# Router, gain rows, waits and the last norm's products, rearranged in a two-block transformer kernel

## The chip, the cores and the metric

One core of one Trainium2 chip. The metric is the device time of the kernel in microseconds, the median of several runs. All data is float32; 256 tokens of width 1024.

## The reference, cut to what matters

```python
# first block: pool + neighbourhood attention, then a mixture of 16 experts, then a gated embedding
x = x + jnp.concatenate([y_pool, y_attn], axis=-1) @ w_out[i]
x = x + expert_choice_ffn(rms_norm(x, norm_ffn[i]), w_router[i], w_gate[i], w_up[i], w_down[i])
g = jax.nn.sigmoid(rms_norm(x, norm_ple[i]) @ w_ple_gate[i])
e = rms_norm(p[i] @ w_ple_proj[i], norm_ple_post[i])
x = x + g * e

def expert_choice_ffn(h, w_router, w_gate, w_up, w_down):
    cap = EC_CAPACITY * S // N_EXPERTS                       # 32 tokens for each expert
    aff = jax.nn.softmax(jnp.einsum('bsd,de->bse', h, w_router).astype(jnp.float32), axis=-1)
    gates, idx = lax.top_k(aff.transpose(0, 2, 1), cap)
    xe = h[bidx, idx]
    ...
    return jnp.zeros_like(h).at[bidx, idx].add(ye * gates[..., None].astype(h.dtype))

# second block: x = x + rmsnorm(mixed branches, g_post_mix); then x = x + rmsnorm(ffn, g_post_ffn)
def rmsnorm(x, g):
    y = xf * lax.rsqrt(jnp.mean(xf * xf, axis=-1, keepdims=True) + EPS)
    return (y * g.astype(jnp.float32)).astype(x.dtype)
```

## The kernel before

The tokens lie in two tiles of 128 partitions (t = 0, 1), and all weights stream from HBM through a ring of slots of 2 MB each that SyncE refills when TensorE has left one. The first block's attention is followed by the router, which picks 32 tokens for each of 16 experts; each expert then needs its 12 slots of weights, one expert after the other. The router is a chain over TensorE, VectorE and ScalarE: logits, softmax, transpose, four rounds of the eight largest, running count, transpose, one-hot selection matrices. Between its steps TensorE runs matmuls without a use (`idle`), and so it counts as busy there. The second block projects and compresses keys and values, runs four groups of heads in a loop (`group`), merges the branches, and ends in a feed-forward layer whose products are made from seven block products (sums of blocks on VectorE). Behind the last product come the totals, the squares (ScalarE), the root (GpSimd), and the scaling, gain and residual (VectorE).

Of the kernel before, what the change touches and what calls it, by code (L numbers as in the profile page):

```python
# [227 lines left out]
def two_blocks(nc, a, out):  # L228
    ctx = ExitStack()
    with ctx:  # L230
# [93 lines left out]
        lgq = gT  # L324
# [91 lines left out]
        ysF = gains[:, 0:D]  # L416
        tT = turned_T[:, KC * T:KC * T + 4 * 512].rearrange("p (q k t) -> p q k t", q=4, k=4)
# [20 lines left out]
        vA_sb, idle_in = sem("vA_sb"), sem("idle_in")  # L438
# [42 lines left out]
        def _(sp):  # L481
# [30 lines left out]
            def expert(e, slots, order=range(12)):  # L512

                for n in order:
                    s = slots[n]
                    if s == 8:
                        sp.wait_ge(maxA, 2 * PAIRS)
                    if s == 9:
                        sp.wait_ge(poolY_ps, PAIRS)
                    if s == 7:  # L520
                        sp.wait_ge(route_ps, 2)
                    r.load(s, strip_of(s, e, n))
# [86 lines left out]
        def _(g_):  # L609
# [49 lines left out]

            def post(base):  # L660

                for t in range(NT):
                    n, col = 26 + 4 * base + 2 * t, 12 + 2 * base + t
                    g_.wait_ge(y_sq, 4 * base + 2 * t + 2)
                    chain(g_.tensor_scalar(stat[:, col:col + 1], sq[:, n:n + 1], sq[:, n + 1:n + 2], EPS, ALU.add, ALU.add))  # L665
                    rooted(col)
                    if base == 0:
                        tile_rooted(5, t, 22 + 2 * t)
# [6 lines left out]
        def _(act):  # L675
            chain = Chain(act, act_chain)
            act.dma_start(consts[:, 0:P], a["consts"][:, 0:P]).then_inc(in_ident, 16)
            act.dma_start(vecs[:, :], a["vecs"]).then_inc(in_ident, 16)
# [75 lines left out]
            act.wait_ge(route_sb, 2)  # L754
# [31 lines left out]
            for c, n in enumerate(("norm_ple_post", "g_post_mix_2", "g_post_ffn_2")):  # L786
                act.dma_start(grows[:, c, :], a[n][0].partition_broadcast(P)).then_inc(in_rows, 16)
            act.dma_start(hgrow, a["ml_head_g_2"][0].partition_broadcast(P)).then_inc(in_rows, 16)
# [38 lines left out]
            for t in range(NT):  # L827
                for h in range(2):
                    act.wait_ge(x3_done, 2 * t + h + 1)
                    half_squares(4, x, t, h)  # L830

# [146 lines left out]
        def _(pe):  # L978
# [33 lines left out]
            pe.wait_ge(idle_in, 1)  # L1012
            idle(6, sA[:, 0, 0, :])
            pe.wait_ge(in_ident, 32)
# [112 lines left out]
            def logits(t):  # L1127
                for k in range(KC):
                    c = k % 4
                    if c == 0:  # L1130
                        pe.wait_ge(hT_done, 5 + 2 * t + k // 4)
                    ins = mm(bank[5][32 * c:32 * c + 32, t * P:(t + 1) * P], wr[:, k, :], hT[:, k, t * P:(t + 1) * P],
                             k < 4, k >= 4)
                return ins
# [12 lines left out]
            pe.wait_ge(route_sb, 1)  # L1147
            for t in range(NT):
                ins = mm(bank[4][:, t * 16:t * 16 + 16], lgq[:, t * P:(t + 1) * P], const("fold"))
            ins.then_inc(route_ps, 1)  # L1150
            idle(5, ident)
            pe.wait_ge(route_sb, 3)
# [4 lines left out]
            pe.wait_ge(route_sb, 4)  # L1157
            for t in range(NT):
                ins = pe.transpose(bank[6][:, t * 16:t * 16 + 16], cumT[:, t * P:(t + 1) * P], ident[0:EXPERTS, 0:EXPERTS])
# [12 lines left out]
            def gather(e, sel):  # L1172

                if sel is sele:
                    pe.wait_ge(sele_sb, e)
                for t in range(NT):
                    for c in range(4):
                        ins = mm(bank[3][32 * c:32 * c + 32, 0:256], sel[:, t, 0, :], xn[:, t, c * 256:(c + 1) * 256],
                                 t == 0, t == NT - 1)
                ins.then_inc(xe_ps, 1)  # L1180
                for t in range(NT):
                    for c in range(4):
                        ins = mm(bank[2][32 * c:32 * c + 32, t * P:(t + 1) * P], sel[:, t, 1, :], ident)
                ins.then_inc(gt_ps, 1)
# [72 lines left out]
            pe.wait_ge(sel_done, 2)  # L1257
# [123 lines left out]
            for t in range(NT):  # L1381
# [8 lines left out]
                for g in range(GROUPS):  # L1390
# [9 lines left out]
                    if t == 1 and g == 0:  # L1400
                        pe.wait_ge(ga_th, 1)
                        for m in range(2):
                            ins = mm(bank[5][0:4, m * T:(m + 1) * T], const("both")[:, 48 + 4 * m:52 + 4 * m], gaT)
                        ins.then_inc(if_ps, 1)
                        for u in range(NT):
                            ins = mm(bank[4][:, T + u * 56:T + u * 56 + 56], gaT[:, u * P:(u + 1) * P], const("both"))
                        ins.then_inc(ga_ps, 1)
            pe.wait_ge(pe_sb, 1)
            pe.wait_ge(kvc_sb, 2)
            r.arrived(2, 1)  # L1410
# [10 lines left out]
            def conv(m, ks=range(KC)):  # L1421

                for k in ks:
                    ins = mm(bank[7 - m][:, T:2 * T], tstrip[0][:, k, m * P:(m + 1) * P], hT[:, k, :], k == 0, k == KC - 1)
                return ins

            r.arrived(0, 1)
            for m in range(2):
                ins = conv(m)
            ins.then_inc(proj_ps, 1)  # L1430
# [16 lines left out]
            pe.wait_ge(st_sb, 2)  # L1447
            pe.wait_ge(kc_sb, 2)
# [48 lines left out]
            def group(g, more):  # L1497
# [9 lines left out]
                pe.nop(nofuse=True)  # L1507
                mm(bank[7][:, T:2 * T], const("ones", 4), negMd[:, bass.ds(g * T, T)]).then_inc(d_ps, 1)
# [8 lines left out]
                pe.nop(nofuse=True)  # L1517
                scores(g, 0)
# [192 lines left out]
            def ff_down(n):  # L1711
# [6 lines left out]
                for q, (l, rr) in enumerate(((a[0][0], w[:, 0, 0]), (a[0][1], w[:, 1, 0]), (ss[:, 1], tt[:, 1]),  # L1718
# [9 lines left out]
                    if q == 6 or n == HALF - 1 and q in (1, 3, 4, 5):  # L1728
                        ins.then_inc(ffo_ps, 1)
# [30 lines left out]
        def _(dve):  # L1760
# [42 lines left out]
            dve.memset(sA[:, 0, 0, :], 1.0).then_inc(idle_in, 1)  # L1803
            dve.wait_ge(in_ident, 32)
# [57 lines left out]
            dve.tensor_copy(lgq, bank[5][:, 0:T]).then_inc(route_sb, 1)  # L1862
            dve.wait_ge(route_ps, 2)
# [7 lines left out]
            dve.wait_ge(route_ps, 3)  # L1871
            chain(dve.tensor_copy(affT, bank[5][0:EXPERTS, 0:T]))
            for it in range(CAP // 8):

                chain(dve.max(m8, affT))
                chain(dve.match_replace(affT, m8, affT, -1.0))
            chain(dve.tensor_scalar(selT, affT, 0.0, None, ALU.is_lt))
            chain(dve.tensor_tensor_scan(cumT, onesT, selT, 0.0, ALU.mult, ALU.add))
            dve.tensor_tensor(cumT, cumT, selT, ALU.mult).then_inc(route_sb, 1)
            dve.wait_ge(route_ps, 4)  # L1880
            chain(dve.tensor_copy(posT, bank[6][:, 0:32].rearrange("p (t e) -> p t e", t=NT)))
            def select(first, n):

                e = slice(first, first + n)
                for t in range(NT):
                    pos = posT[:, t, e].unsqueeze(2).broadcast_to([P, n, CAP])
                    aff = lgE[:, t, e].unsqueeze(2).broadcast_to([P, n, CAP])
                    place = const("iota1").unsqueeze(1).broadcast_to([P, n, CAP])
                    chain(dve.tensor_tensor(selall[:, e, t, 0, :], pos, place, ALU.is_equal))
                    dve.tensor_tensor(selall[:, e, t, 1, :], selall[:, e, t, 0, :], aff, ALU.mult).then_inc(sel_done, 1)  # L1890
# [43 lines left out]
            dve.wait_ge(in_rows, 16 * 4)  # L1934
# [340 lines left out]
            def post(base, scale):  # L2275

                for t in range(NT):
                    c = 12 + 2 * base + t
                    dve.wait_ge(rs_done, 19 + t if base else 15 + 2 * t)
                    for h in range(2):  # L2280
                        o = slice(h * 512, (h + 1) * 512)
                        y = yF[:, t, h, :] if base else bank[2 * t + h]
                        chain(dve.scalar_tensor_tensor(out=ysF[:, o], in0=y, scalar=rst[:, c:c + 1],  # L2283
                                                       in1=grows[:, 1 + base, o], op0=ALU.mult, op1=ALU.mult))
                        dve.scalar_tensor_tensor(out=x[:, t, o], in0=ysF[:, o], scalar=scale, in1=x[:, t, o],  # L2285
                                                 op0=ALU.mult, op1=ALU.add).then_inc(x4_done, 1)
                    if not base:
                        tile_normed(5, x, xF, t)
                        tile_gained(5, 4, t)

            sums_in(1, 1)
            post(0, 0.5)
# [62 lines left out]
            total(v2F, bank[2], v3F)  # L2355
            total(v3F, bank[3], v2F)
            dve.wait_ge(ffo_ps, HALF + 2)
            total(yF[:, 0, 1, :], bank[4], v3F, ff_h)
            dve.wait_ge(ffo_ps, HALF + 3)
            total(v2F, bank[5], v2F)  # L2360
            total(yF[:, 1, 1, :], bank[3], v2F, ff_h)
            dve.wait_ge(ffo_ps, HALF + 4)
            total(yF[:, 1, 0, :], bank[6], v2F, ff_h)
            post(1, 1.0)
# [122 lines left out]
```

## Time and profile before

| what | value |
|---|---|
| time, median of 3 runs | 1666.66 us (1666.62 to 1672.29) |
| profiled execution: time, span | 1666.4 us, 1664.6 us |
| busy: PE, DVE, ACT, POOL | 81%, 31%, 11%, 2% of the span |
| PE idle ahead of expert matmuls, waiting for their weights | 248.8 us |
| DMA: 60 to 70, 100 to 110 us | 249, 0 GB/s |
| DMA from 140 to 160 us, and in most of the stretch up to about 1000 us | 429 GB/s, about 430 GB/s |
| queue q10 (ScalarE's transfers) | 3.10 MB, 0.5% of the 16 engines' time |
| last TensorE matmul, last VectorE operation, end | about 1655.1, 1662.2, 1664.6 us |

The span is the part of the execution that the trace covers. PE is TensorE's matmul, PEld its weight load, DVE is VectorE, ACT ScalarE, POOL GpSimd, and a name with a q (SPq, ACTq) is the issue of a transfer. The busy share of PE holds the matmuls without a use, so an engine that is busy ahead of the experts need not be at work there.

### The profile page before, as it was taken

How to read it: one execution, taken by the hardware profiler on the slowest of the kernel's cores; microseconds unless marked ns; L12 is line 12 of the kernel's file. 1: busy time of each engine (PE TensorE's matmuls, PEld its weight loads, DVE VectorE, ACT ScalarE, POOL GpSimd, SP SyncE). 2: the span in 40 equal slices, each digit the busy share in tenths (PEclk: the TensorE clock that was granted, in tenths of full speed). 3: DMA queues.
4: the chain of work that ended last, by engine and by line, in shares of the span. 5: the costliest groups of instructions: out<-in, count | busy, mean ns of one | idle time of the engine just before them, and what ended most of it. 6: DMA issues, size and time to landing. Idle time of an engine off the chain costs nothing. (4 is left out here: it accounts for less than half of the span.)

```text
span 1664.6 us, 21143 instructions
## 1 busy us (share of the span) xinstructions
PE 1346.3 (81%) x8808; PEld 777.4 (47%) x8808; DVE 512.6 (31%) x1055; ACT 188.5 (11%) x496; POOL 39.2 (2%) x104
## 2 busy tenths in 40 slices
PE   9998566666667656765666679999999999999997
PEld 5553121121113111311122123688888999599953
DVE  3432011011101101100110110445555664467875
ACT  2320010000000000000000000214443000100000
POOL 1100000000000000000000000000000000000000
PEclk9999797788779878988888899999999999999999
DMA  9668999999999999999999999613342442444332
GB/s 401 267 252 363 430 428 434 428 431 430 434 426 434 429 430 436 430 429 430 433 430 428 433 430 427 289 67 115 117 167 87 177 179 75 195 153 152 126 142 85
DMA packets 30621, 517.98 MB, mean 311 GB/s; under 512 B 3425, under 2 KB 4449, under 8 KB 7137
## 3 DMA queue, kind: packets, MB, share of 16 engines
q1 hardware_dynamic: 28640, 514.01, 73.9%
q10 hardware_dynamic: 1920, 3.10, 0.5%
q8 instruction: 46, 0.75, 0.2%
q14 instruction: 15, 0.11, 0.0%
HBM read 515.53 MB, written 1.05 MB: 310 GB/s over the span
## 5 line engine op out<-in xcount | busy, mean ns | idle before, releaser
L982 PE MATMUL ps<-ring,scr 128*32 128x512 f32 (+2 forms) x3130 | 472.6, 731 | 254.3 <-DMA ring<-in_experts 248.8
L982 PEld LDWEIGHTS ps<-ring,scr 128*32 128x32 f32 (+1 forms) x3130 | 121.9, 132 | 579.9 <-issue 296.0
L982 PE MATMUL ps<-turned_T,ring 128*128 128x128 f32 (+1 forms) x1760 | 245.2, 299 | 1.8 <-DVE scr L2057 1.0
L982 PEld LDWEIGHTS ps<-turned_T,ring 128*128 128x128 f32 x1760 | 227.4, 192 | 15.3 <-issue 5.5
L982 PE MATMUL ps<-scr 128*128 128x128 f32 (+10 forms) x876 | 163.4, 381 | 16.9 <-DVE scr L1916 12.2
L982 PEld LDWEIGHTS ps<-scr 128*128 128x128 f32 (+4 forms) x876 | 92.7, 178 | 82.4 <-issue 43.9
L982 PE MATMUL ps<-ring,turned_T 128*128 128x128 f32 (+3 forms) x512 | 128.9, 410 | 0.3 <-DMA ring<-in_w_in 0.2
L1909 DVE SCALAR_TENSOR_TENSOR scr<-scr,ps 128x512 f32<-128x512 f32 x16 | 11.0, 687 | 302.2 <-PE ps L982 302.2
L982 PEld LDWEIGHTS ps<-ring,turned_T 128*128 128x128 f32 x512 | 82.1, 191 | 44.3 <-issue 32.0
L1919 DVE TENSOR_TENSOR x<-x,ps 128x512 f32<-128x512 f32 x60 | 41.2, 687 | 194.9 <-PE ps L982 194.9
L1907 DVE SCALAR_TENSOR_TENSOR scr<-scr,ps 128x512 f32<-128x512 f32 x16 | 11.0, 687 | 224.5 <-ACT scr L770 224.5
L772 ACT ACTIVATE scr<-ps 128x512 f32<-128x512 f32 x16 | 9.6, 597 | 336.7 <-PE ps L1212 336.7
L982 PE MATMUL ps<-scr,ring 128*128 128x128 f32 (+1 forms) x448 | 46.4, 284 | 0.7 <-issue 0.7
L982 PEld LDWEIGHTS ps<-scr,ring 128*128 128x128 f32 (+1 forms) x448 | 45.1, 195 | 1.3 <-issue 1.3
L2311 DVE TENSOR_TENSOR xn<-xn,ps 128x256 f32<-128x256 f32 (+1 forms) x73 | 30.6, 431 | 24.9 <-PE ps L982 23.5
L982 PE MATMUL ps<-turned_T,later 128*128 128x128 f32 x320 | 36.5, 275 | 0.0
L982 PEld LDWEIGHTS ps<-turned_T,later 128*128 128x128 f32 x320 | 36.1, 192 | 0.0
L770 ACT ACTIVATE scr<-ps 128x512 f32<-128x512 f32 x16 | 9.6, 597 | 227.8 <-PE ps L982 227.8
L982 PE MATMUL ps<-scr,turned_T 128*128 128x256 f32 (+1 forms) x96 | 28.6, 454 | 2.0 <-DVE turned_T L1795 1.1
L982 PE MATMUL ps<-later,ring 128*128 128x256 f32 x128 | 28.3, 379 | 0.0
L2186 DVE TENSOR_TENSOR scr<-scr,ps 128x256 f32<-128x256 f32 x56 | 23.6, 421 | 15.0 <-PE ps L982 13.3
L982 PE MATMUL ps<-ring,xn 128*128 128x512 f32 x64 | 27.6, 592 | 0.0
(309 smaller groups left out, 1028.7 us busy)
## 6 DMA issues: line engine op xcount, KB each, us to landing
ring<-in_experts SPq DMA_DIRECT2D x69, 4096.0 KB, 23.3
ring<-in_experts SPq DMA_DIRECT2D x50, 2048.0 KB, 22.0
ring<-in_w_ffn_in SPq DMA_DIRECT2D x11, 2048.0 KB, 7.8
ring<-in_w_merge SPq DMA_DIRECT2D x10, 2048.0 KB, 7.8
ring<-in_w_ffn_down SPq DMA_DIRECT2D x11, 1024.0 KB, 4.8
ring<-in_w_out SPq DMA_DIRECT2D x4, 2048.0 KB, 25.6
ring<-in_w_ml SPq DMA_DIRECT2D x4, 2048.0 KB, 7.7
ring<-in_w_nsa SPq DMA_DIRECT2D x4, 2048.0 KB, 7.8
```

Source lines behind the costliest of these rows:

```text
L770: act.activation(thE, bank[0], ACT.Tanh, scale=0.5).then_inc(gate_th, 1)
L772: act.activation(hTe.rearrange("p c n -> p (c n)"), bank[2], ACT.Copy).then_inc(ht_sb, 1)
L982: return pe.matmul(o, l, rr, start=start, stop=stop)
L1907: chain(dve.scalar_tensor_tensor(out=thE, in0=thE, scalar=1.0, in1=bank[0], op0=ALU.add, op1=ALU.mult))
L1909: dve.scalar_tensor_tensor(out=hE, in0=thE, scalar=0.5, in1=bank[1], op0=ALU.mult, op1=ALU.mult)\
L1919: dve.tensor_tensor(x[:, t, h * 512:(h + 1) * 512], x[:, t, h * 512:(h + 1) * 512], bank[(6, 4)[t] + h], ALU.add).then_inc(x_acc, 1)
L2186: ins = dve.tensor_tensor(o, p, q, ALU.add)
L2311: ins = dve.tensor_tensor(o, p, q, ALU.add)
```

## The change

- Router: the logits come out of TensorE with tokens on partitions (the normed, turned tokens are the weights operand, the router the moving one, 16 columns); the copy and the fold behind them go. The first of the eight-largest rounds reads PSUM. The selection and its running count are turned separately and multiplied behind the transpose. The 0/1 matrices of the first two experts are made first, and expert 0 starts on them; the scaled ones follow.
- Rows: two of three rows of gains and the heads' row are loaded after the first block instead of after the second expert.
- Waits and vectors: TensorE's first transposes no longer wait for the vectors; half of the first convolution product moves ahead of the compression; the waits for the gates' state and the compressed keys move from ahead of the group loop into it.
- Product: in the last norm, GpSimd multiplies the first token tile by the row of gains, ahead of the root; VectorE does the same for the second tile. One operation per half then does root and residual.

```diff
             def logits(t):
                 for k in range(KC):
-                    c = k % 4
-                    if c == 0:
+                    if k % 4 == 0:
                         pe.wait_ge(hT_done, 5 + 2 * t + k // 4)
-                    ins = mm(bank[5][32 * c:32 * c + 32, t * P:(t + 1) * P], wr[:, k, :], hT[:, k, t * P:(t + 1) * P],
-                             k < 4, k >= 4)
+                    ins = mm(bank[4][:, t * EXPERTS:(t + 1) * EXPERTS], hT[:, k, t * P:(t + 1) * P], wr[:, k, 0:EXPERTS],
+                             k == 0, k == KC - 1)
...
-            pe.wait_ge(route_sb, 1)
-            for t in range(NT):
-                ins = mm(bank[4][:, t * 16:t * 16 + 16], lgq[:, t * P:(t + 1) * P], const("fold"))
-            ins.then_inc(route_ps, 1)
...
-            pe.wait_ge(route_sb, 4)
-            for t in range(NT):
-                ins = pe.transpose(bank[6][:, t * 16:t * 16 + 16], cumT[:, t * P:(t + 1) * P], ident[0:EXPERTS, 0:EXPERTS])
+            for n, row in enumerate((selT, cumT)):
+                pe.wait_ge(route_sb, 3 + n)
+                for t in range(NT):
+                    ins = pe.transpose(bank[6][:, (2 * n + t) * EXPERTS:(2 * n + t + 1) * EXPERTS], row[:, t * P:(t + 1) * P],
+                                       ident[0:EXPERTS, 0:EXPERTS])
...
             dve.wait_ge(route_ps, 1)
-            dve.tensor_copy(lgq, bank[5][:, 0:T]).then_inc(route_sb, 1)
...
-            chain(dve.tensor_copy(affT, bank[5][0:EXPERTS, 0:T]))
...
-            chain(dve.tensor_tensor_scan(cumT, onesT, selT, 0.0, ALU.mult, ALU.add))
-            dve.tensor_tensor(cumT, cumT, selT, ALU.mult).then_inc(route_sb, 1)
+            dve.tensor_tensor_scan(cumT, onesT, selT, 0.0, ALU.mult, ALU.add).then_inc(route_sb, 1)
...
             chain(dve.tensor_copy(posT, bank[6][:, 0:32].rearrange("p (t e) -> p t e", t=NT)))
+            chain(dve.tensor_tensor(posT, posT, bank[6][:, 32:64].rearrange("p (t e) -> p t e", t=NT), ALU.mult))
...
-            pe.wait_ge(sel_done, 2)
+            pe.wait_ge(sel_done, 1)
             pe.wait_ge(xn_done, 4)
             expert(0, FIRST_SLOTS, selall[:, 0], True)
...
-            for c, n in enumerate(("norm_ple_post", "g_post_mix_2", "g_post_ffn_2")):
-                act.dma_start(grows[:, c, :], a[n][0].partition_broadcast(P)).then_inc(in_rows, 16)
-            act.dma_start(hgrow, a["ml_head_g_2"][0].partition_broadcast(P)).then_inc(in_rows, 16)
+            act.dma_start(grows[:, 0, :], a["norm_ple_post"][0].partition_broadcast(P)).then_inc(in_rows, 16)
...
                     half_squares(4, x, t, h)
+            act.dma_start(hgrow, a["ml_head_g_2"][0].partition_broadcast(P)).then_inc(in_rows, 16)
+            for c, n in enumerate(("g_post_mix_2", "g_post_ffn_2")):
+                act.dma_start(grows[:, 1 + c, :], a[n][0].partition_broadcast(P)).then_inc(in_rows, 16)
...
+            r.arrived(2, 1)
+            r.arrived(0, 1)
+            pe.wait_ge(kvc_sb, 1)
+            conv(1)
             pe.wait_ge(pe_sb, 1)
             pe.wait_ge(kvc_sb, 2)
-            r.arrived(2, 1)
...
-            pe.wait_ge(st_sb, 2)
-            pe.wait_ge(kc_sb, 2)
...
+            def gained_row(n, t, h):
+
+                o = slice(h * 512, (h + 1) * 512)
+                g_.wait_ge(ff_h, 2 * FF_STEPS + n + 1)
+                g_.tensor_tensor(zF[t][:, o], yF[:, t, h, :], grows[:, 2, o], ALU.mult).then_inc(staged, 1)
...
+            def finished(t, h):
+
+                o = slice(h * 512, (h + 1) * 512)
+                dve.scalar_tensor_tensor(out=x[:, t, o], in0=zF[t][:, o], scalar=rst[:, 14 + t:15 + t], in1=x[:, t, o],
+                                         op0=ALU.mult, op1=ALU.add).then_inc(x4_done, 1)
+
+            dve.wait_ge(rs_done, 19)
+            for h in range(2):
+                dve.wait_ge(staged, 7 * GROUPS + h + 1)
+                finished(0, h)
+            dve.wait_ge(ff_h, 2 * FF_STEPS + 4)
+            for h in range(2):
+                o = slice(h * 512, (h + 1) * 512)
+                chain(dve.tensor_tensor(zF[1][:, o], yF[:, 1, h, :], grows[:, 2, o], ALU.mult))
+            dve.wait_ge(rs_done, 20)
+            for h in range(2):
+                finished(1, h)
```

## Rows read from the trace of the kernel before

**Rows 1.** Timeline, router: start us, us, engine, line, op, out<-in, count [idle before <-releaser].

```profile
117.75 0.43 PE L982 MATMUL ps<-turned_T,small 128*32 128x128 f32 x8 [0.43 <-DVE turned_T L1795]
118.25 0.42 DVE L1862 COPY scr<-ps 128x256 f32<-128x256 f32 x1 [0.55 <-PE ps L982]
118.72 0.62 PE L982 MATMUL ps<-consts,scr 128*128 128x16 f32 x4 [0.55 <-DVE scr L1862]
...
121.51 0.41 DVE L1872 COPY scr<-ps 16x256 f32<-16x256 f32 x1 [0.48 <-PE ps L1154]
...
126.82 0.41 DVE L1879 TENSOR_TENSOR scr<-scr 16x256 f32<-16x256 f32 x1
```

**Rows 2.** Page, groups: busy, mean ns of one | idle before, releaser.

```profile
L982 PE MATMUL ps<-ring,scr 128*32 128x512 f32 (+2 forms) x3130 | 472.6, 731 | 254.3 <-DMA ring<-in_experts 248.8
...
L982 PE MATMUL ps<-turned_T,ring 128*128 128x128 f32 (+1 forms) x1760 | 245.2, 299 | 1.8 <-DVE scr L2057 1.0
```

**Rows 3.** Timeline of the tail.

```profile
1656.52 0.75 DVE L2283 SCALAR_TENSOR_TENSOR gains<-scr,rst,gains 128x512 f32<-128x512 f32 x1
...
1661.47 0.69 DVE L2285 SCALAR_TENSOR_TENSOR x<-gains,x 128x512 f32<-128x512 f32 x1
```

More of the change, by code:

```diff
@@ L323, in two_blocks @@
         gT = B(T)
-        lgq = gT
         ysb = B(D)
@@ L416, in two_blocks @@
         ysF = gains[:, 0:D]
+        zF = [ysF, xn_flat[:, D:2 * D]]
         tT = turned_T[:, KC * T:KC * T + 4 * 512].rearrange("p (q k t) -> p q k t", q=4, k=4)
@@ L437, in two_blocks @@
             sem(n) for n in ("sA_ps", "maxA", "expA", "pA", "ptA_ps", "ptA_sb", "oA_ps", "yA_attn"))
-        vA_sb, idle_in = sem("vA_sb"), sem("idle_in")
+        vA_sb, in_vecs = sem("vA_sb"), sem("in_vecs")
         out1_ps, x1_done, mkv_ps, mkv_sb = sem("out1_ps"), sem("x1_done"), sem("mkv_ps"), sem("mkv_sb")
@@ L520, in expert @@
                     if s == 7:
-                        sp.wait_ge(route_ps, 2)
+                        sp.wait_ge(route_ps, 1)
                     r.load(s, strip_of(s, e, n))
@@ L663, in post @@
                     n, col = 26 + 4 * base + 2 * t, 12 + 2 * base + t
+                    if base and t == 0:
+                        gained_row(0, 0, 0)
+                        gained_row(1, 0, 1)
                     g_.wait_ge(y_sq, 4 * base + 2 * t + 2)
@@ L677, in _ @@
             act.dma_start(consts[:, 0:P], a["consts"][:, 0:P]).then_inc(in_ident, 16)
-            act.dma_start(vecs[:, :], a["vecs"]).then_inc(in_ident, 16)
+            act.dma_start(vecs[:, :], a["vecs"]).then_inc(in_vecs, 16)
             act.dma_start(consts[:, P:NCONST], a["consts"][:, P:NCONST]).then_inc(in_tables, 16)
@@ L752, in _ @@
                     half_squares(2, x, t, h)
-            act.wait_ge(route_sb, 2)
+            act.wait_ge(route_sb, 1)
             for t in range(NT):
@@ L1010, in idle @@
                     mm(o[:, 0:a.shape[1]], a[:, 0:P], a)
-            pe.wait_ge(idle_in, 1)
+            pe.wait_ge(dve_chain, 1)
             idle(6, sA[:, 0, 0, :])
-            pe.wait_ge(in_ident, 32)
+            pe.wait_ge(in_ident, 16)
             for t in range(NT):
@@ L1146, in _ @@
             logits(1).then_inc(route_ps, 1)
-            pe.wait_ge(route_sb, 1)
-            for t in range(NT):
-                ins = mm(bank[4][:, t * 16:t * 16 + 16], lgq[:, t * P:(t + 1) * P], const("fold"))
-            ins.then_inc(route_ps, 1)
             idle(5, ident)
-            pe.wait_ge(route_sb, 3)
+            pe.wait_ge(route_sb, 2)
             for t in range(NT):
@@ L1180, in gather @@
                 ins.then_inc(xe_ps, 1)
+                if sel is not sele:
+                    pe.wait_ge(sel_done, 2)
                 for t in range(NT):
@@ L1407, in _, with conv @@
                         ins.then_inc(ga_ps, 1)
+            def conv(m, ks=range(KC)):
+                for k in ks:
+                    ins = mm(bank[7 - m][:, T:2 * T], tstrip[0][:, k, m * P:(m + 1) * P], hT[:, k, :], k == 0, k == KC - 1)
+                return ins
+            r.arrived(2, 1)
+            r.arrived(0, 1)
+            pe.wait_ge(kvc_sb, 1)
+            conv(1)
             pe.wait_ge(pe_sb, 1)
             pe.wait_ge(kvc_sb, 2)
-            r.arrived(2, 1)
             w1 = tslot[2].rearrange("p (l h) -> p l h", l=CMP_L)
@@ L1419, in _ @@
             ins.then_inc(cmp_ps, 1)
[L1421 to L1430, printed above, removed]
+            conv(0).then_inc(proj_ps, 1)
             pe.wait_ge(em_sb, 1)
@@ L1507, in group @@
                 pe.nop(nofuse=True)
+                pe.wait_ge(st_sb, 1)
                 mm(bank[7][:, T:2 * T], const("ones", 4), negMd[:, bass.ds(g * T, T)]).then_inc(d_ps, 1)
@@ L1517, in group @@
                 pe.nop(nofuse=True)
+                pe.wait_ge(st_sb, 2)
+                pe.wait_ge(kc_sb, 2)
                 scores(g, 0)
@@ L1727, in ff_down @@
                         ins.then_inc(tfree[FF_SLOTS[(FF_STEPS + n - 1) % 4]], 1)
-                    if q == 6 or n == HALF - 1 and q in (1, 3, 4, 5):
+                    if q == 6 or n == HALF - 1 and q:
                         ins.then_inc(ffo_ps, 1)
@@ L1801, in gained @@
                     tile_gained(c, b0, t)
-            dve.memset(sA[:, 0, 0, :], 1.0).then_inc(idle_in, 1)
-            dve.wait_ge(in_ident, 32)
+            chain(dve.memset(sA[:, 0, 0, :], 1.0))
+            dve.wait_ge(in_vecs, 16)
             gained(0, 0)
@@ L1861, in _ @@
             dve.wait_ge(route_ps, 1)
-            dve.tensor_copy(lgq, bank[5][:, 0:T]).then_inc(route_sb, 1)
-            dve.wait_ge(route_ps, 2)
             chain(dve.tensor_reduce(nmE, bank[4][:, 0:32].rearrange("p (t e) -> p t e", t=NT), AX, ALU.max, negate=True))
@@ L1870, in _ @@
             dve.tensor_tensor(lgE, lgE, smE.unsqueeze(2).broadcast_to([P, NT, EXPERTS]), ALU.mult).then_inc(route_sb, 1)
-            dve.wait_ge(route_ps, 3)
-            chain(dve.tensor_copy(affT, bank[5][0:EXPERTS, 0:T]))
[L1873 to L1877, printed above, removed]
-            chain(dve.tensor_tensor_scan(cumT, onesT, selT, 0.0, ALU.mult, ALU.add))
-            dve.tensor_tensor(cumT, cumT, selT, ALU.mult).then_inc(route_sb, 1)
-            dve.wait_ge(route_ps, 4)
+            dve.wait_ge(route_ps, 2)
+            for it in range(CAP // 8):
+                aff = affT if it else bank[5][0:EXPERTS, 0:T]
+                chain(dve.max(m8, aff))
+                chain(dve.match_replace(affT, m8, aff, -1.0))
+            dve.tensor_scalar(selT, affT, 0.0, None, ALU.is_lt).then_inc(route_sb, 1)
+            dve.wait_ge(route_sb, 3)
+            dve.tensor_tensor_scan(cumT, onesT, selT, 0.0, ALU.mult, ALU.add).then_inc(route_sb, 1)
+            dve.wait_ge(route_ps, 3)
             chain(dve.tensor_copy(posT, bank[6][:, 0:32].rearrange("p (t e) -> p t e", t=NT)))
+            chain(dve.tensor_tensor(posT, posT, bank[6][:, 32:64].rearrange("p (t e) -> p t e", t=NT), ALU.mult))
             def select(first, n):
@@ L1886, in select @@
                     pos = posT[:, t, e].unsqueeze(2).broadcast_to([P, n, CAP])
+                    place = const("iota1").unsqueeze(1).broadcast_to([P, n, CAP])
+                    ins = dve.tensor_tensor(selall[:, e, t, 0, :], pos, place, ALU.is_equal)
+                ins.then_inc(sel_done, 1)
+                dve.wait_ge(sel_done, 3 if first else 1)
+                for t in range(NT):
                     aff = lgE[:, t, e].unsqueeze(2).broadcast_to([P, n, CAP])
-                    place = const("iota1").unsqueeze(1).broadcast_to([P, n, CAP])
-                    chain(dve.tensor_tensor(selall[:, e, t, 0, :], pos, place, ALU.is_equal))
-                    dve.tensor_tensor(selall[:, e, t, 1, :], selall[:, e, t, 0, :], aff, ALU.mult).then_inc(sel_done, 1)
+                    ins = dve.tensor_tensor(selall[:, e, t, 1, :], selall[:, e, t, 0, :], aff, ALU.mult)
+                ins.then_inc(sel_done, 1)
             select(0, 2)
@@ L1933, in _ @@
             dve.wait_ge(e_sq, 2)
-            dve.wait_ge(in_rows, 16 * 4)
+            dve.wait_ge(in_rows, 16)
             rsqrt(rst[:, 12:14], sq[:, 24:26], D, 2)
@@ L2273, in sums_down, with mixed @@
                 dve.tensor_tensor(tt[:, 3], w[:, 1, 0], tt[:, 1], ALU.subtract).then_inc(ff_sum, 1)
-            def post(base, scale):
+            def mixed():
                 for t in range(NT):
-                    c = 12 + 2 * base + t
-                    dve.wait_ge(rs_done, 19 + t if base else 15 + 2 * t)
+                    dve.wait_ge(rs_done, 15 + 2 * t)
                     for h in range(2):
                         o = slice(h * 512, (h + 1) * 512)
[L2282 to L2285, printed above, removed]
+                        chain(dve.scalar_tensor_tensor(out=ysF[:, o], in0=bank[2 * t + h], scalar=rst[:, 12 + t:13 + t],
+                                                       in1=grows[:, 1, o], op0=ALU.mult, op1=ALU.mult))
+                        dve.scalar_tensor_tensor(out=x[:, t, o], in0=ysF[:, o], scalar=0.5, in1=x[:, t, o],
                                                  op0=ALU.mult, op1=ALU.add).then_inc(x4_done, 1)
-                    if not base:
-                        tile_normed(5, x, xF, t)
-                        tile_gained(5, 4, t)
+                    tile_normed(5, x, xF, t)
+                    tile_gained(5, 4, t)
             sums_in(1, 1)
-            post(0, 0.5)
+            dve.wait_ge(in_rows, 16 * 4)
+            mixed()
             b = hT.rearrange("p (j k) (t n) -> p j t k n", j=2, t=NT)
@@ L2355, in _ @@
             total(v2F, bank[2], v3F)
+            dve.wait_ge(ffo_ps, HALF + 2)
             total(v3F, bank[3], v2F)
-            dve.wait_ge(ffo_ps, HALF + 2)
+            dve.wait_ge(ffo_ps, HALF + 3)
             total(yF[:, 0, 1, :], bank[4], v3F, ff_h)
-            dve.wait_ge(ffo_ps, HALF + 3)
+            dve.wait_ge(ffo_ps, HALF + 4)
             total(v2F, bank[5], v2F)
             total(yF[:, 1, 1, :], bank[3], v2F, ff_h)
-            dve.wait_ge(ffo_ps, HALF + 4)
+            dve.wait_ge(ffo_ps, HALF + 5)
             total(yF[:, 1, 0, :], bank[6], v2F, ff_h)
-            post(1, 1.0)
+            def finished(t, h):
[13 more added lines that the diff above has]
+                finished(1, h)
 _NAMES = ["x", "p", "norm_ple_post", "mem_2", "ml_head_g_2", "g_post_mix_2", "g_post_ffn_2"]
```

## The prediction

> For most of its run the kernel is bound by the transfers of the expert weights: TensorE idles 248.8 us for them [rows 2], while the DMA moves about 430 GB/s. Ahead of that stretch the slots are full, and the next load is released only when the first expert has begun; so what the router saves ahead of it should reach the end. Behind it TensorE is nearly always busy, and the tail after the last product is VectorE's alone.
>
> The router: the copy and the fold, from 118.25 to 119.34 us, go (-1.1) [rows 1]. The logits get dearer: eight matmuls over 16 columns with new weights cost, by the fold's four in 0.62 us, about 1.2 us where the last eight took 0.43 (+0.8). The 16x256 copy and product, 0.41 us each, leave the path (-0.8) [rows 1]; the small product added and the selection split in two about cancel, with perhaps 0.2 left. Sum -1.3 us.
>
> The rows: two rows of gains and the heads' row, 1.25 MB when spread over 128 partitions, leave the DMA-bound stretch for a quieter one: at 430 GB/s about -2.9 us, the largest term, if the bytes are hidden there. The waits ahead of the group loop: at most the 1.0 us that TensorE waits for L2057 [rows 2]. The start: perhaps -0.3.
>
> The tail: VectorE does eight operations of 0.75 and 0.69 us between 1656.52 and 1662.16 us [rows 3]; two become GpSimd's. That would be -1.4, but the same GpSimd makes the roots afterwards and a product may hold them up; I take -0.7.
>
> Together some -6 us: 1660.6 us, with a range of 1657.2 to 1664.6. In the strongest way to a slower end the moved rows now compete with the weights that TensorE needs next, which the new order also wants earlier: 3 us of waiting there, a root 1 us late in the tail, and the bytes' gain lost in the stretch, would give 1667.5 us. Chances: faster by over 0.5% 0.17, within 0.5% 0.78, slower by over 0.5% 0.05.

## The result, and the profile after

The changed kernel takes 1660.57 us (median of 8 runs, 1659.53 to 1662.28) against 1666.56 us for the kernel before on the same chip: ratio 0.9957, 95% interval 0.9945 to 0.9969. That is 6.0 us, inside the range that was forecast and within 0.1 us of the forecast time. The sum came out, but one of its terms has the wrong sign; the stages show it. The eight runs of the changed kernel lie near 1659.5 (two), 1660.6 (four) and 1662.2 us (two), so a kernel that ran only once below is judged by the stages of its trace and not by its time.

The table takes six events that both traces have, and gives the time between one and the next. All starts come from the two timelines, and the differences are worked out from them.

| stage, from event to event | before: to, us | after: to, us | length before | length after | difference |
|---|---|---|---|---|---|
| start, to the first logits | 115.74 | 115.70 | 115.74 | 115.70 | 0.0 |
| router, to the first matmul on expert weights | 131.35 | 131.80 | 15.61 | 16.10 | +0.5 |
| experts, to the copy of the last expert's turned hidden values | 1037.65 | 1034.94 | 906.30 | 903.14 | -3.2 |
| to the first products of the group loop | 1105.30 | 1100.76 | 67.65 | 65.82 | -1.8 |
| second block, to TensorE's last matmuls | 1654.07 | 1649.52 | 548.77 | 548.76 | 0.0 |
| tail, to the end of VectorE's last operation | 1662.16 | 1656.38 | 8.09 | 6.86 | -1.2 |
| output, to the end of the span | 1664.6 | 1658.9 | 2.4 | 2.5 | +0.1 |

At the start, the first transposes of the kernel before (L988) waited for the vectors; those of the changed kernel (L998) do not. Yet they begin no earlier, as the six matmuls without a use ahead of them took longer. The first two rows are of the kernel before, the last two of the changed one:

```profile
1.18 4.24 PE L982 MATMUL ps<-scr 128*128 128x256 f32 x12 [1.18 <-DVE scr L1803]
6.36 1.97 PE L988 MATMUL ps<-consts,x 128*128 128x128 f32 x16 [0.94 <-DMA vecs<-in_vecs]
...
1.18 5.49 PE L992 MATMUL ps<-scr 128*128 128x256 f32 x12 [1.18 <-DVE scr L1813]
6.46 2.22 PE L998 MATMUL ps<-consts,x 128*128 128x128 f32 x16
```

The page's groups of the kernel after answer to [rows 2] (busy, mean ns of one | idle before, releaser):

```profile
L992 PE MATMUL ps<-ring,scr 128*32 128x512 f32 (+2 forms) x3130 | 475.3, 734 | 248.3 <-DMA ring<-in_experts 243.6
...
L992 PE MATMUL ps<-turned_T,ring 128*128 128x128 f32 (+1 forms) x1760 | 245.2, 299 | 0.8 <-DVE turned_T L1805 0.8
```

TensorE idles 5.2 us less for expert weights (243.6 against 248.8), and the wait of 1.0 us ahead of the group loop has gone. The 5.2 us are more than the stage gained, as TensorE's busy time in the same group grew by 2.7 us, from 472.6 to 475.3. The page counts the same 517.98 MB of transfers in both kernels: nothing is saved in bytes, only the stretch in which they move is another.

The router got longer, not shorter. The timeline of the kernel after answers to [rows 1]:

```profile
115.70 1.86 PE L992 MATMUL ps<-small,turned_T 128*128 128x16 f32 x16
...
117.41 0.63 PE L998 MATMUL ps<-consts,x 128*128 128x128 f32 x4
117.88 2.04 PE L992 MATMUL ps<-small,turned_T 128*128 128x16 f32 x16
...
119.76 2.48 PE L992 MATMUL ps<-consts 128*128 128x128 f32 x10
...
119.96 0.19 DVE L1872 TENSOR_REDUCE scr<-ps 128x2 f32<-128x32 f32 x1 [1.19 <-PE ps L992]
...
122.04 0.63 PE L1159 MATMUL ps<-consts,scr 128*16 128x128 f32 x2
122.46 5.40 PE L992 MATMUL ps<-consts 128*128 128x128 f32 x44
122.71 0.42 DVE L1883 MAX8 scr<-ps 16x8 f32<-16x256 f32 x1 [1.10 <-PE ps L1159]
...
131.80 5.79 PE L992 MATMUL ps<-ring,scr 128*32 128x512 f32 x52 [0.52 <-DVE scr L1914]
```

The same steps in the kernel before:

```profile
115.74 0.64 PE L982 MATMUL ps<-turned_T,small 128*32 128x128 f32 x16
116.31 0.65 PE L988 MATMUL ps<-consts,x 128*128 128x128 f32 x4
...
119.19 1.36 PE L982 MATMUL ps<-consts 128*128 128x128 f32 x10
```

The logits of one token tile take 1.86 us, where the kernel before had 0.64 us, and the last turning (L998) waits behind the first sixteen: it starts at 117.41 us, before at 116.31 us. VectorE's reduction over the logits (TENSOR_REDUCE) starts at 119.96 us although copy and fold are gone; before it came at 119.38 us. Then the ten idle matmuls (119.76 us) take 2.48 us instead of 1.36 and are in the way of the transpose (L1159). The granted clock by windows (us, busy time of PE, PEld, DVE, ACT, POOL, PEclk, DMA share, GB/s) shows why:

```profile
117.00:119.00 2.00, 2.00 (x19) 1.92 (x19) 0.69 (x1) 0.00 (x0) 0.86 (x2) 1.00 0.75 221
...
120.00:121.00 1.00, 1.00 (x6) 1.00 (x7) 0.57 (x3) 0.62 (x4) 0.00 (x0) 0.50 0.85 360
121.00:122.00 1.00, 1.00 (x6) 0.96 (x6) 0.36 (x2) 1.00 (x3) 0.00 (x0) 0.50 1.12 475
122.00:123.00 1.00, 1.00 (x7) 0.89 (x5) 0.29 (x1) 1.00 (x2) 0.00 (x0) 0.50 0.98 410
```

From the end of the two blocks of narrow logits on, the granted clock is 0.50, the level of 1.2 GHz, for some 3 us; in the kernel before it is 1.00 in every window of the router.

The tail's timeline answers to [rows 3]:

```profile
1647.78 1.29 POOL L664 TENSOR_TENSOR gains<-scr,gains 128x512 f32<-128x512 f32 x1 [199.00 <-DVE scr L2322]
1649.82 1.29 POOL L664 TENSOR_TENSOR gains<-scr,gains 128x512 f32<-128x512 f32 x1 [0.75 <-DVE scr L2322]
1650.31 0.18 ACT L983 ACTIVATION_READ_ACCUMULATOR scr<-scr 128x1 f32 x1
1651.21 0.30 POOL L674 TENSOR_SCALAR stat<-sq 128x1 f32<-128x1 f32 x1
...
1652.19 1.42 DVE L2380 SCALAR_TENSOR_TENSOR x<-gains,rst,x 128x512 f32<-128x512 f32 x2 [0.46 <-POOL rst L615]
1653.53 1.40 DVE L2390 TENSOR_TENSOR xn<-scr,gains 128x512 f32<-128x512 f32 x2
1654.97 1.41 DVE L2380 SCALAR_TENSOR_TENSOR x<-xn,rst,x 128x512 f32<-128x512 f32 x2
```

VectorE does six operations behind the root instead of eight, from 1652.19 to 1656.38 us: 4.2 us instead of 5.6. The squares of the first token tile are ready at 1650.49 us, but GpSimd goes on to the root (L674) only at 1651.21 us, behind its second product, which ends at 1651.11 us. In the kernel before it went on 0.10 us behind the squares:

```profile
1655.25 0.19 ACT L973 ACTIVATION_READ_ACCUMULATOR scr<-scr 128x1 f32 x1
1655.54 0.30 POOL L665 TENSOR_SCALAR stat<-sq 128x1 f32<-128x1 f32 x1 [202.21 <-ACT scr L973]
```

So the product holds up the root by 0.6 us. Measured from the start of TensorE's last matmuls (1654.07 us before, 1649.52 us after), the squares come 0.4 us earlier than before, at 0.97 us instead of 1.37 us; the change also lets the totals wait for TensorE's last products one by one, which the diff above leaves out. VectorE's first scaling comes 0.2 us later than before.

### The profile page after: what moved, and what is told of

Same layout as the page of the kernel before. It is cut to its first block and busy times, and to the rows that moved or that the text cites. A ratio compares the mean times of both kernels' runs of the same rounds, so it can differ in the third digit from the quotient of the medians.

```text
span 1658.9 us, 21145 instructions
## 1 busy us (share of the span) xinstructions
PE 1353.0 (82%) x8806; PEld 781.9 (47%) x8806; DVE 510.1 (31%) x1051; ACT 188.6 (11%) x496; POOL 41.7 (3%) x106
## 2 busy tenths in 40 slices
DMA packets 30620, 517.98 MB, mean 312 GB/s; under 512 B 3424, under 2 KB 4448, under 8 KB 7136
## 5 line engine op out<-in xcount | busy, mean ns | idle before, releaser
L992 PE MATMUL ps<-ring,scr 128*32 128x512 f32 (+2 forms) x3130 | 475.3, 734 | 248.3 <-DMA ring<-in_experts 243.6
L781 ACT ACTIVATE scr<-ps 128x512 f32<-128x512 f32 x16 | 9.6, 597 | 326.1 <-PE ps L1221 326.1
```

The lines of the kernel that those rows point to most:

```text
L781: act.activation(hTe.rearrange("p c n -> p (c n)"), bank[2], ACT.Copy).then_inc(ht_sb, 1)
L992: return pe.matmul(o, l, rr, start=start, stop=stop)
```

## The experiments

In the expectations, the operation called the last expert's tanh, at 1037.65 us before and 1034.94 us after, is ScalarE's copy of that expert's turned hidden values (L772 before, L781 after), which follows the tanh. The numbers belong to that copy.

### The rows put back, all else of the change kept

```diff
-            act.dma_start(grows[:, 0, :], a["norm_ple_post"][0].partition_broadcast(P)).then_inc(in_rows, 16)
+            for c, n in enumerate(("norm_ple_post", "g_post_mix_2", "g_post_ffn_2")):
+                act.dma_start(grows[:, c, :], a[n][0].partition_broadcast(P)).then_inc(in_rows, 16)
+            act.dma_start(hgrow, a["ml_head_g_2"][0].partition_broadcast(P)).then_inc(in_rows, 16)
...
-            act.dma_start(hgrow, a["ml_head_g_2"][0].partition_broadcast(P)).then_inc(in_rows, 16)
-            for c, n in enumerate(("g_post_mix_2", "g_post_ffn_2")):
-                act.dma_start(grows[:, 1 + c, :], a[n][0].partition_broadcast(P)).then_inc(in_rows, 16)
...
-            dve.wait_ge(in_rows, 16)
+            dve.wait_ge(in_rows, 16 * 4)
```

> The changed kernel with the two rows of gains and the heads' row loaded after the second expert again, and nothing else put back. Theory (the 1.31 MB of rows take the DMA engines' time from the expert weights): the strips of the third expert land about 3.2 us later than in the changed kernel, the last expert's tanh comes at about 1038 instead of 1034.94 us, and the time is about 1663.8 us, ratio to the kernel before about 0.998. Rival (the gain between the second and the third expert comes from the router's earlier releases or from jitter of the stream): the strips land as in the changed kernel, and the time stays near 1660.6 us, ratio 0.996.

Measured: 1663.8 us (median of 10), ratio to the kernel before 0.9979 (0.9969 to 0.999). Its timeline, with the first matmul on expert weights and the copy for the last expert:

```profile
130.82 4.50 PE L991 MATMUL ps<-ring,scr 128*32 128x512 f32 x40 [0.52 <-DVE scr L1913]
...
1037.18 0.60 ACT L781 ACTIVATE scr<-ps 128x512 f32<-128x512 f32 x1 [22.98 <-PE ps L1220]
```

The experts take 1037.18 - 130.82 = 906.36 us, as in the kernel before (906.30) and not as in the changed one (903.14). So putting back the rows alone brings back the 3.2 us; the rival, which had the time near 1660.6 us, falls. The place fits too: from the copy of the second expert's turned hidden values to that of the third's it took 66.03 us (191.56 to 257.59), in the changed kernel 63.13 us (192.56 to 255.69), and the rows are issued in between, at 213 to 215 us. That is 2.9 of the 3.2 us.

The run gave something that was not asked for. Its router is the changed one, yet in the profiled execution it took 15.17 us from the first logits (115.65 us) instead of 16.10. The windows tell why (columns as above):

```profile
117.00:119.00 2.00, 2.00 (x19) 1.92 (x19) 0.69 (x1) 0.00 (x0) 0.82 (x2) 1.00 0.93 254
...
120.00:121.00 1.00, 1.00 (x10) 0.86 (x8) 0.49 (x3) 0.70 (x5) 0.00 (x0) 1.00 1.00 426
121.00:122.00 1.00, 0.47 (x5) 0.40 (x5) 0.36 (x2) 1.00 (x3) 0.00 (x0) 1.00 1.08 459
```

Here the clock stayed at 1.00, and the ten idle matmuls took 1.36 us instead of 2.48. The same router code with and without the fall differs by 16.10 - 15.17 = 0.93 us: that is the price of the fall. (With the waits put back, below, the clock fell as well, and the router took 16.10 us again.)

### The rows alone moved, in the kernel before

```diff
-            for c, n in enumerate(("norm_ple_post", "g_post_mix_2", "g_post_ffn_2")):
-                act.dma_start(grows[:, c, :], a[n][0].partition_broadcast(P)).then_inc(in_rows, 16)
-            act.dma_start(hgrow, a["ml_head_g_2"][0].partition_broadcast(P)).then_inc(in_rows, 16)
+            act.dma_start(grows[:, 0, :], a["norm_ple_post"][0].partition_broadcast(P)).then_inc(in_rows, 16)
...
+            act.dma_start(hgrow, a["ml_head_g_2"][0].partition_broadcast(P)).then_inc(in_rows, 16)
+            for c, n in enumerate(("g_post_mix_2", "g_post_ffn_2")):
+                act.dma_start(grows[:, 1 + c, :], a[n][0].partition_broadcast(P)).then_inc(in_rows, 16)
...
-            dve.wait_ge(in_rows, 16 * 4)
+            dve.wait_ge(in_rows, 16)
...
             sums_in(1, 1)
+            dve.wait_ge(in_rows, 16 * 4)
             post(0, 0.5)
```

> The kernel before with the rows alone moved behind the first block, and nothing else of the change. Theory (bytes out of the DMA-bound stretch): everything up to the second expert stands as before, the last expert's tanh comes about 3.2 us earlier (1034.5 instead of 1037.65 us), nothing is given back behind it, and the time is about 1663.4 us, ratio 0.998. Rival (the stream is paced by something else, or the rows cost the same in their new place): 1666 to 1667 us, ratio 1.000.

Measured: 1663.47 us (median of 10), ratio 0.998 (0.9965 to 0.9994). Its timeline, with the same two events and the first products of the group loop:

```profile
131.72 3.64 PE L983 MATMUL ps<-ring,scr 128*32 128x512 f32 x32 [0.52 <-DVE scr L1902]
...
1034.90 0.60 ACT L772 ACTIVATE scr<-ps 128x512 f32<-128x512 f32 x1 [22.66 <-PE ps L1213]
...
1102.52 10.62 PE L983 MATMUL ps<-turned_T,ring 128*128 128x256 f32 x48 [0.98 <-DVE scr L2058]
```

The experts take 903.18 us, 3.1 us less than before. From there to the loop it takes 67.62 us, before 67.65: in their new place the rows cost nothing. Moving the rows is worth 3.2 us by itself, just over half of the whole gain.

One part of the expectation missed. Up to the second expert things did not stand as before: its copy came 60.74 us behind the first matmul on expert weights (192.46 - 131.72), in the kernel before 62.25 us (193.60 - 131.35), although the rows are issued only behind it. So a single expert's time scatters by more than 1 us for reasons that no run here shows, and later experts make it up. The whole stretch does not scatter: 906.30 and 906.36 us in the two traces with the rows in it, 903.14 to 903.18 in the four without.

### The old logits, copy and fold, all else of the change kept

```diff
-                    ins = mm(bank[4][:, t * EXPERTS:(t + 1) * EXPERTS], hT[:, k, t * P:(t + 1) * P], wr[:, k, 0:EXPERTS],
-                             k == 0, k == KC - 1)
+                    ins = mm(bank[5][32 * c:32 * c + 32, t * P:(t + 1) * P], wr[:, k, :], hT[:, k, t * P:(t + 1) * P],
+                             k < 4, k >= 4)
...
+            pe.wait_ge(route_sb, 1)
+            for t in range(NT):
+                ins = mm(bank[4][:, t * 16:t * 16 + 16], lgq[:, t * P:(t + 1) * P], const("fold"))
+            ins.then_inc(route_ps, 1)
...
             dve.wait_ge(route_ps, 1)
+            dve.tensor_copy(lgq, bank[5][:, 0:T]).then_inc(route_sb, 1)
+            dve.wait_ge(route_ps, 2)
```

> The changed kernel with the logits, the copy and the fold of the kernel before; the other router changes stay. Theory (the logits with tokens on partitions cost more than the copy and the fold: they hold up the last turning, and TensorE's granted clock falls to half behind them, so the transpose comes late): the granted clock stays at 1.0 between 115 and 130 us, the first of the eight-largest starts at about 121.6 us instead of 122.71, and the first matmul on expert weights at about 130.5 us instead of 131.80 (131.35 in the kernel before). The span falls by about 1.3 us against the changed kernel. Rival (the rest of the router's changes gain nothing or lose by themselves): the first matmul on expert weights at 131.4 us or later.

Measured: 1659.35 us in one run, span 1657.5 us. Its timeline:

```profile
115.93 0.64 PE L993 MATMUL ps<-turned_T,small 128*32 128x128 f32 x16
...
116.50 0.66 PE L999 MATMUL ps<-consts,x 128*128 128x128 f32 x4
...
121.70 0.42 DVE L1891 MAX8 scr<-ps 16x8 f32<-16x256 f32 x1 [0.48 <-PE ps L1165]
...
130.51 4.07 PE L993 MATMUL ps<-ring,scr 128*32 128x512 f32 x36 [0.52 <-DVE scr L1922]
...
1033.68 0.60 ACT L782 ACTIVATE scr<-ps 128x512 f32<-128x512 f32 x1 [22.98 <-PE ps L1227]
```

And one window:

```profile
120.00:125.00 5.00, 4.46 (x41) 4.25 (x40) 3.67 (x13) 2.87 (x6) 0.00 (x0) 1.00 1.00 419
```

From the first logits to the first expert matmul it takes 14.58 us (130.51 - 115.93): 1.03 less than the kernel before, 1.52 less than the changed kernel. So the rest of the router's changes gains 1.0 us, and the new logits lose 1.5 us: 0.93 by the clock, where it falls, and 15.17 - 14.58 = 0.59 without it. The first expert matmul comes 1.29 us earlier than in the changed kernel, the last expert's copy 1.26 us and the end of the span 1.4 us: a router gain reaches the end one for one. The time alone would not show it, as two of the changed kernel's eight runs took 1659.5 us too.

### The waits and the convolution put back, all else of the change kept

```diff
-            r.arrived(2, 1)
-            r.arrived(0, 1)
-            pe.wait_ge(kvc_sb, 1)
-            conv(1)
             pe.wait_ge(pe_sb, 1)
             pe.wait_ge(kvc_sb, 2)
+            r.arrived(2, 1)
...
-            conv(0).then_inc(proj_ps, 1)
+            r.arrived(0, 1)
+            for m in range(2):
+                ins = conv(m)
+            ins.then_inc(proj_ps, 1)
...
+            pe.wait_ge(st_sb, 2)
+            pe.wait_ge(kc_sb, 2)
...
-                pe.wait_ge(st_sb, 1)
...
-                pe.wait_ge(st_sb, 2)
-                pe.wait_ge(kc_sb, 2)
```

> The changed kernel with the convolution's halves together behind the compression, and the waits for the gates' state and the compressed keys ahead of the group loop again. Theory: TensorE idles again for 0.7 us ahead of the compression and for about 1.0 us ahead of the loop, the loop's first products start about 1.8 us later against the last expert than in the changed kernel, and the span grows by about 1.8 us, to 1660.7 us. Rival (the moved waits are hidden anyway, or come back inside the loop): the span stays at 1658.9 us.

Measured: 1662.37 us in one run, span 1660.6 us. Its timeline, with the compression and the loop's first products:

```profile
1034.86 0.60 ACT L781 ACTIVATE scr<-ps 128x512 f32<-128x512 f32 x1 [22.96 <-PE ps L1221]
...
1084.61 8.60 PE L992 MATMUL ps<-scr,ring 64*128 64x75 f32 x128 [0.73 <-issue]
...
1102.48 10.62 PE L992 MATMUL ps<-turned_T,ring 128*128 128x256 f32 x48 [0.98 <-DVE scr L2069]
```

Beside it, the kernel after, the same timeline:

```profile
1034.94 0.60 ACT L781 ACTIVATE scr<-ps 128x512 f32<-128x512 f32 x1 [22.95 <-PE ps L1221]
...
1087.38 8.61 PE L992 MATMUL ps<-scr,ring 64*128 64x75 f32 x128
...
1100.76 10.63 PE L992 MATMUL ps<-turned_T,ring 128*128 128x256 f32 x48
```

Both idle times are back, 0.73 and 0.98 us, and the way from the last expert to the loop is 67.62 us again instead of 65.82. In the changed kernel half of the convolution fills the first, and the second has gone. It does not come back in the loop: from the loop's first products to TensorE's last matmuls it takes 548.76 us in both (1102.48 to 1651.24, and 1100.76 to 1649.52). The span differs by 1.7 us; the single time, 1662.37 us, shows nothing by itself, as two of the changed kernel's eight runs took 1662.1 and 1662.3 us.

## Why the prediction was right in its sum and wrong in the router

The main cause of the gain of 6.0 us (ratio 0.9957) is the move of two rows of gains and the heads' row, 1.31 MB when spread over 128 partitions, out of the stretch in which TensorE waits for expert weights. With the rows alone put back the changed kernel took 1663.8 us instead of 1660.57, and with the rows alone moved the old kernel took 1663.47 us instead of 1666.7. From the first expert matmul to the last expert it takes 906.3 us with the rows in that stretch and 903.2 without, whichever kernel is taken (two traces with, four without, alike within 0.1 us). The rest comes from two waits of TensorE ahead of the second block's loop (1.8 us) and from the tail (1.2 us); the router, which was to give 1.3 us, took 0.5.

- The rows, forecast at -2.9 us: measured -3.2. The step was to take the bytes moved at the rate of the full DMA stretch, and it held. The bytes were put at 1.25 MB; they are (2 x 1024 + 512) columns of 4 bytes on 128 partitions, 1.31 MB, and 1.31 MB in 3.16 us is 415 GB/s, beside about 430 GB/s in the stretch. That the price follows the bytes is inferred from this nearness; no run varied the bytes by themselves. In the Trainium skill, the page "DMA: Bandwidth & Descriptors", section "Where 436 GB/s comes from", gives the 16 ports of SBUF a ceiling of 435.2 GB/s; the trace of the kernel before agrees for the stretch as a whole, with 429 GB/s from 131 to 1035 us, though a window of 20 us reads up to 442 (193 to 213 us, with the rows put back). The second half of the step held too: with the rows alone moved, the stretch that now holds them took 67.62 us against 67.65.
- The router, forecast at -1.3 us: measured +0.5. The step that failed is the price of the logits with tokens on partitions, set at +0.8 us and against 1.1 us for the copy and the fold that go (the copy of the partial logits out of PSUM and the second product that adds them up). What was priced came out: the copy and the fold took 1.1 us, and the last eight matmuls cost 0.64 us more (VectorE's next operation starts 1.19 us behind the last turned values, before 0.55). Two things were missed. First, only the last eight matmuls were priced, but the first tile's sixteen stand on the path as well: they take 1.86 us instead of 0.64, and the last turning, which needs TensorE too, starts 1.1 us later. Second, at the end of these narrow matmuls TensorE's granted clock fell from 1.00 to 0.50 for some 3 us, and the matmuls without a use that stand between the steps then ran into the transposes. With the old logits, copy and fold put back and all else kept, the first expert matmul came 14.58 us behind the first logits, against 16.10 in the changed kernel and 15.61 before. So the new logits cost 1.5 us net where the clock falls and 0.6 where it does not (with the rows put back, the same router had the clock at 1.00 throughout and took 15.17 us).
- The rest of the router (a copy and a product off the path, the selection split), forecast at -1.0 us within the router's -1.3: measured -1.03, that is 15.61 us from the first logits to the first expert matmul before, less the 14.58 with only the old logits put back.
- The waits ahead of the loop, forecast at -1.0 us at most: measured -1.8. The wait of 1.0 us, which the copy of the gates' state ended last (right behind those of the compressed keys), is gone, as said. The term was too small: the idle 0.7 us ahead of the compression, which half of the convolution now fills, was not in the sum. With both put back alone the span rose from 1658.9 to 1660.6 us.
- The tail, forecast at -0.7 us: measured -1.2. The two operations less are worth 1.4 us as counted (5.6 us of VectorE become 4.2), and the loss by GpSimd's products ahead of the root, taken as 0.7 us, measured 0.6. What the sum left out is that the squares come 0.4 us earlier, in all four traces with the changed tail against the two without; so VectorE starts only 0.2 us later. In the Trainium skill, the page "GPSIMD Engine Reference", section "4.1 Engine selection", calls GpSimd about twice as slow as VectorE on elementwise operations with two inputs; the trace agrees: the same product took 1.29 us there and 0.70 us on VectorE.
- The start, forecast at -0.3 us: measured 0.0. The first logits came at 115.70 us instead of 115.74. TensorE's first transposes no longer waited for the vectors, but began at 6.46 us against 6.36, behind matmuls without a use that took 5.49 us against 4.24; why these differ is not shown. With the rows put back and with the old logits the transposes did begin earlier, at 5.85 and 5.84 us, and TensorE then idled 0.65 and 0.73 us for the first weights: in five of the six traces the first product on weights starts between 8.41 and 8.51 us. The step left out that wait. In the sixth, the kernel before with the rows alone moved, it starts at 8.72 us and the first logits come at 116.12 us, so some 0.4 us of this start are scatter or gain, which these runs do not tell apart.
- The way to a slower end (the moved rows compete with the weights that TensorE needs next) did not come: with the rows alone moved, the following stage was no longer than before (67.62 against 67.65 us).

The terms as measured give -5.7 us by the two spans (-6.0 by the medians); the forecast terms add up to -6.2, called some -6. Misses of 1.8 us in the router and 0.3 at the start were nearly made up by 0.8 us more from the waits, 0.5 from the tail and 0.3 from the rows. The largest term held, for the reason given as far as the runs show it; that the time was met to 0.1 us is luck, as the other misses cancelled.

## What to carry to other kernels

In a stretch bound by transfers, bytes that are not needed there cost time however far off their consumer is, here 3.2 us for 1.31 MB: look for small loads that were issued early only because a queue was free, and move them to where the DMA idles. When an operand pair of a matmul is swapped to save a copy, price the weight loads: a matmul over 16 columns with new 128x128 weights took as long here as one over 128. And price all of a block that another step waits behind on the same engine, not only its end. When a sum comes out, still compare it term by term.

## What the runs showed of the hardware

- A fall of TensorE's clock without idle time in the rows. From 115.70 to 119.92 us TensorE ran 32 matmuls over 16 columns, each with new weights, and four of a turning between them; the rows show it busy for all of 117 to 119 us. The granted clock is 1.00 up to 119 us, 0.86 on average from 119 to 120 us and 0.50 from 120 to 123 us, and by 124 us it was back at 1.00. In two of the three profiled executions of the new router (the changed kernel, and the one with the waits put back) it fell; in one (the rows put back) it did not. With the old logits, which run 32 matmuls of 128 columns in 1.5 us and wait in between, it stayed at 1.00 in all three profiled executions. What decides it is not shown by these runs.
- The price of narrow matmuls: sixteen over 16 columns took 1.86 us, 116 ns each, and the weight-load row is nearly full meanwhile (1.92 of 2.00 us); the 44 matmuls without a use over 128 columns, with 128x128 weights as well, took 5.08 us, 115 ns each (kernel before). At full clock, the number of columns made no difference there.
